# Moving the weight buffers and the split activations to other SBUF byte offsets

### What is the reference?

```python
proj = h @ w_in                                  # many slices of 1024 columns and fewer
x = x + mixed @ w_out
x = x + (silu(h @ w_ffn_gate) * (h @ w_ffn_up)) @ w_ffn_down      # width 2816; three times in all
x = x + sigmoid(rms_norm(x) @ w_ple_gate) * (p @ w_ple_proj)
```

### What does the change do?

Offsets only; no instruction is added or taken away. A slot grows from 8,320 bytes (32.5 x 256) to 8,448 (33 x 256), so that both slots of a buffer have the same offset modulo 256. 128 bytes are put in ahead of `whi` and again behind `wlo`, so that `whi` and `wlo` alone move by 128 modulo 256 in slot 0. `raw` keeps its start, and the arena moves by 1,024 bytes in all, which is a multiple of 256. `hs` (and `sq`, which lies over it) moves by 1,024 and another 128. With the multiples of 256 that the change names, the offsets modulo 256 are:

| buffer | before | after |
|---|---|---|
| `raw` slot 0, slot 1 | 128, 0 | 128, 128 |
| `whi`, `wlo` slot 0, slot 1 | 128, 0 | 0, 0 |
| `hs` | 192 | 64 |
| `hid`, `ms1`, `ms2`, `osplit` | 64 | 64 |

```diff
-SLOT = 4 * FVL
+SLOT = 4 * FVL + 32
...
         raw = fixed("raw", (2, SLOT))
+        top[0] += 128
         whi = fixed("whi", (2, SLOT), F32R)
         wlo = fixed("wlo", (2, SLOT), F32R)
+        top[0] += 128
         tmp = fixed("tmp", (4, T))
...
         base = top[0]
-        hs_off = base + 4 * ARENA
+        hs_off = base + 4 * ARENA + 128
```

### What does the profiler show before the change?

The page is one execution under the profiler, slowest core; times in us unless marked ns, Lnnn a source line. Parts: engine busy times, 40 slices in busy tenths (PEclk is TensorE's granted clock), DMA queues, the critical chain, the costliest instruction groups (busy, mean ns, idle before and its releaser), DMA issues.

```text
span 1057.7 us, 22212 instructions
## 1 busy us (share of the span) xinstructions
PE 1047.9 (99%) x8760; PEld 1020.3 (96%) x8760; DVE 741.0 (70%) x1098; ACT 579.6 (55%) x880; POOL 77.0 (7%) x92
## 2 busy tenths in 40 slices
PE   9999999999999999999999999999999999999998
PEld 8899999999999999999999999898889999999998
DVE  6799988747876666657666677667986876665666
ACT  5456655576565544556544445455666664554553
POOL 0000000001310000111000001041001300000110
PEclk9999999999999999999999999999999999999999
DMA  6356433344556554555555456464335455554563
GB/s 235 129 173 217 162 123 120 120 160 170 190 181 217 190 186 146 198 204 190 205 196 194 148 193 217 173 207 162 137 120 199 171 191 196 198 203 146 195 222 120
DMA packets 32444, 187.81 MB, mean 178 GB/s; under 512 B 3832, under 2 KB 7552, under 8 KB 14720
## 3 DMA queue, kind: packets, MB, share of 16 engines
q1 hardware_dynamic: 31472, 185.58, 50.3%
q0 software_dynamic: 416, 1.06, 0.4%
q10 hardware_dynamic: 496, 0.33, 0.2%
HBM read 184.98 MB, written 1.06 MB: 176 GB/s over the span
## 4 chain that ended last, share of the span: by engine, by line
PE 87%; DVE 6%; ACT 1%; issue 1%; DVEq 0%; ACTq 0%
PE acc L681 83%; PE area_a L681 2%; PE area_t L681 2%; DVE wlo L1575 2%; DVE s_sum L2133 0%; ACT he L1179 0%; ACT whi L1179 0%; PE area_t L947 0%; ACT s_a L1179 0%; DVE mask L1780 0%; DVE st L1765 0%; DVE score L1805 0%; DVE s_z L2135 0%; DVE s_a L2131 0%; DVE s_z L2037 0%
## 5 line engine op out<-in xcount | busy, mean ns | idle before, releaser
L681 PE MATMUL acc<-hs,whi 128*128 128x256 f32 x3584 | 624.6, 279 | 2.9 <-DVE wlo L1575 2.7
L681 PEld LDWEIGHTS acc<-hs,whi 128*128 128x128 f32 x3584 | 541.9, 187 | 10.1 <-issue 7.1
L681 PE MATMUL acc<-hs,wlo 128*128 128x256 f32 x1792 | 496.8, 277 | 0.0
L1179 ACT ACTIVATE whi<-raw 128x1024 fp32r<-128x1024 f32 (+3 forms) x379 | 357.2, 978 | 162.8 <-PE acc L681 136.6
L1575 DVE TENSOR_TENSOR wlo<-raw,whi 128x1024 fp32r<-128x1024 f32 (+4 forms) x259 | 272.1, 1092 | 98.5 <-ACT whi L1179 97.4
L681 PEld LDWEIGHTS acc<-hs,wlo 128*128 128x128 f32 x1792 | 336.1, 188 | 0.2
L681 PE MATMUL acc<-hid,whi 128*128 128x256 f32 x1056 | 180.9, 277 | 0.2 <-DVE wlo L1575 0.2
L681 PEld LDWEIGHTS acc<-hid,whi 128*128 128x128 f32 x1056 | 159.2, 188 | 0.4 <-DVE wlo L1575 0.4
L681 PE MATMUL acc<-hid,wlo 128*128 128x256 f32 x528 | 146.0, 277 | 0.0
L1663 DVE TENSOR_TENSOR wlo<-raw,whi 128x1024 fp32r<-128x1024 f32 x120 | 141.2, 1219 | 4.3 <-ACT whi L1179 4.2
L1676 DVE TENSOR_TENSOR hbuf<-acc,sbuf 128x256 f32<-128x256 f32 x66 | 28.0, 425 | 115.4 <-PE acc L681 112.0
(11 more groups left out here) (316 smaller groups left out, 1029.2 us busy)
## 6 DMA issues: line engine op xcount, KB each, us to landing
raw<-in_w_gu SPq DMA_DIRECT2D x66, 1024.0 KB, 4.8
raw<-in_w_dn SPq DMA_DIRECT2D x48, 704.0 KB, 4.0
raw<-in_w_up SPq DMA_DIRECT2D x10, 1024.0 KB, 4.8
raw<-in_w_gates1b SPq DMA_DIRECT2D x8, 1024.0 KB, 4.7
raw<-in_w_out SPq DMA_DIRECT2D x8, 1024.0 KB, 4.8
raw<-in_w_qk SPq DMA_DIRECT2D x8, 1024.0 KB, 4.8
raw<-in_w_gates SPq DMA_DIRECT2D x8, 1024.0 KB, 4.8
raw<-in_w_projT_b SPq DMA_DIRECT2D x7, 1024.0 KB, 4.8
```

The source lines that it names most:

```text
L681: return nc.tensor.matmul(out, w, m, start=start, stop=stop, skip_group_check=True)
L1179: return nc.scalar.activation(out, in_, f, **kw)
```

### How fast was the old version?

| | |
|---|---|
| median of 3 runs | 1059.19 us (1059.03 to 1059.95) |
| span of the profiled execution | 1057.7 us |
| the first run's own time | 1059.95 us |
| PE busy | 1047.9 us, 99% of the span, 8760 matmuls |
| PEld busy | 1020.3 us |
| DVE busy | 741.0 us, 70% |
| ACT busy | 579.6 us, 55% |
| DMA | 187.81 MB, mean 178 GB/s |
| PEclk | 9 in every one of 40 slices |

### What did the forecast say?

The prediction took TensorE to bound the kernel, with 87% of the chain that ended last. Its terms summed to 0 us on 1059.19, so it forecast 1059.2 us, with a range of 1057.8 to 1060.4 us.

### Did it help?

Run time went up by 2.0%.

The kernel after took 1081.58 us in the median of five runs (1076.81 to 1082.14), the kernel before beside it 1059.42 us (1059.03 to 1059.95): a ratio of 1.0202, 95% interval 1.019 to 1.0214. It is about 22 us slower.

A forecast was written before the change was run, and what follows sets the result against it.

The forecast's parts named there:

- TensorE bounds the kernel, and nothing is added or removed.: Whole kernel: TensorE's work is 87% of the chain that ended last, VectorE's 6%; the change removes and adds no instruction.
- The kernel before already holds the comparison: Gate/up and down stages: both run at 113.3 ns a matmul over both slots, so PE gains 0 within some 0.1%.
- The splits might suffer from source and destination at different offsets: Splits from `raw` to `whi` and `wlo`: a new 128 difference might cost them some 3%, 2 us, giving 1061.5 us.
- The strongest way to the slower side: The splits costing some 3% more, 2 us, to 1061.5 us; chance of slower by over 0.2% was 0.08.
- `hs` at 64 is no slower than at 192.: Moving operand: `hid` at 64 in the down stage runs at 113.3 ns, like `hs` at 192 in gate/up.

### Why was the prediction wrong?

The prediction forecast no change, 1059.2 us within 1057.8 to 1060.4, and the kernel took 1081.58 us.

**Main cause.** In this kernel a stream of 128x256 matmuls (a run of them without a wait or other work between) runs at one of two lasting paces, 113.3 ns or 117.8 ns for one matmul, at the full granted clock in both. Streams mostly begin at the slower. In the kernel before, the two slots of each weight buffer stood 128 bytes apart modulo 256 in SBUF, and the trace has the streams of gate/up tiles change to the faster pace exactly at a boundary between two slots, and keep it to the end of their stage. Padding the slots to equal offsets took these steps away: 5,084 matmuls more ran at 117.8 ns, which at 4.44 ns each is 22.6 us, against 22.0 us between the spans. The slot padding put alone into the kernel before made it take 1073.39 us against 1059.49; taken alone out of the kernel after, it brought 1058.07 us. So the padding is needed for any of the loss and makes 14 of the 22 us by itself. The other 8 us come only when it is joined by the two other moves, `whi` and `wlo` by 128 and the split x (`hs`) from 192 to 64, and no run tells these two apart. With the padding alone, the trace shows the step from `hs` at 192 to `hid` at 64 bringing the faster pace to the first and third down stages; in the kernel after, with both at 64, that step is gone. It would account for most of the rest, as those two stages hold some 1,150 matmuls at the faster pace, 5.1 us at 4.44 ns; by itself it was not tested.

Point by point:

- *TensorE bounds the kernel, and nothing is added or removed.* Right: the loss is in its busy time, 1069.8 us against 1047.9 for the same 8,760 matmuls.
- *The kernel before already holds the comparison: `hs` at 192 and `hid` at 64, slots at 128 and 0, all at 113.3 ns, so the gain on TensorE is 0 to within 0.1%.* This is the step that failed. The numbers were right, but the inference took a pace to belong to the offsets of the matmul under way, where the runs show it to depend on what the stream went through before. The combination weight at 0, moving operand at 64 ran at 113.3 ns in slot 1 of the kernel before because the stream had come to the faster pace earlier; in the kernel after, the same combination runs at 117.8 ns from 320 to 490 us, but at 113.3 ns around 70 us. A stretch in which slots alternate can't show what a stream would do in which they never differ. And the two stretches that were read, 352 to 371 us and 432 to 443 us, both ran at 113.3 ns: the trace of before has the slow pace ahead of them, up to 314.6 us, where it changes.
- *The splits might suffer from source and destination at different offsets, up to 1061.5 us.* (Its own terms, 2 us on 1059.2, give 1061.2.) This did not occur: VectorE's took 1215 to 1219 ns (1216 to 1221 before) and ScalarE's 1042 to 1062 ns (1042 to 1066 before).
- *The strongest way to the slower side.* It lay in TensorE's pace, which the prediction had closed, and not in the splits.
- *`hs` at 64 is no slower than at 192.* For this move alone that is so: put alone into the kernel before, it gave 1059.54 us against 1059.49.

What the runs leave open: why a step of the offset lets the pace change, and why not every one does. The traces narrow it down. The weight's offset less that of the moving operand, modulo 256, is 192 or 64 in these layouts, and slow streams became fast almost only where it went from 192 to 64 from one tile or stage to the next (behind 43 of 53 such steps, behind none of 31 the other way, in the kernel before and four other layouts); in the kernel after it is 192 throughout. No run was made to test this, and it is not the whole rule. With only the slots equal, the step of the moving operand from 192 to 64 brought the fast pace for the first down stage but not for the second; with `wlo` set 128 bytes off `whi`, so that the weight's offset steps at every third matmul, the kernel stayed at 1081.21 us. In the kernel before the pace is also lost at some steps: on entering each down stage, where slot and moving operand step at once, one block of 66 matmuls falls back to 117.8 ns. Open too is what makes a stream start at one pace or the other. The five runs of the kernel after lie between 1076.81 and 1082.14 us, those of the kernel before between 1059.03 and 1059.95; whether more streams start fast in the quicker ones is not shown, as one run of each was profiled.

The Trainium skill (TensorE: Matmul & The Clock Gate, Back-to-back issue gap) puts the gap of a warm matmul with 256 columns, taken by itself and without the weight loads that a stream has between them, at 262 cycles; at 2.4 GHz that is an estimate of 109.2 ns. The measured streams, which have a weight load for every matmul, stand above it at both paces, 113.3 and 117.8 ns, and the measurements decide here.

### What carries over to other kernels?

Where TensorE is bound by its own stream, take the spacing of matmul starts along the whole trace, not in one stretch: 4 ns in 113 is 22 us here, and no view of busy shares shows it. If two paces appear, look for the instruction where one changes to the other and for what changes in the operands there; a uniform, "aligned" layout was the slower one here, and buffer padding is worth a run of its own in each part. A comparison inside one trace holds only if what is compared has no memory of what ran ahead of it.

### What was not expected of the hardware?

- Two lasting matmul paces at a granted clock of 1.00: 113.3 and 117.8 ns (118.9 ns with `wlo` 128 bytes off `whi`), held over hundreds of matmuls, with DMA shares of 0.47 to 0.57 making no difference in windows of 20 us inside the long streams of the kernel after (172 or 173 matmuls in each of seven).
- The change from one to the other comes without a wait, and in the gate/up stages it repeats to within one matmul when the buffers are moved by multiples of 256 bytes (1059.32 us against 1059.49).
- The offset modulo 256 of the two slots against each other was worth 1.3% by itself and 2% together with the two other moves, where the place of the split x by itself was worth nothing measurable (1059.54 us against 1059.49).
